# Decay distances on ScalarE, and two projections by column halves that end tile by tile with the norm

**Profile.** One profiled execution on the slowest core, in us unless ns is written; L12 is line 12 of the kernel. 1 busy time (PEld: TensorE's weight loads), 2 busy tenths in 40 slices (PEclk: granted clock), 3 DMA queues, 4 the chain that ended last, 5 costly groups with the idle time before them and its releaser, 6 DMA issues. The chain is left out here.

```text
span 3825.7 us, 48456 instructions
## 1 busy us (share of the span) xinstructions
PE 3491.9 (91%) x17860; PEld 2906.4 (76%) x17860; DVE 2741.4 (72%) x3129; ACT 1965.4 (51%) x2530; POOL 703.6 (18%) x605
## 2 busy tenths in 40 slices
PE   4989999899869999999999996889899988879998
PEld 2769999777758888888888883667688766768876
DVE  5777777586569999999999995867676245753323
ACT  4533434322258888888888883356222133742322
POOL 1007767000001001001001002066000012820000
PEclk8989999999979999999999998899899999999999
DMA  5326011375369999999999994611466222013321
GB/s 172 113 101 252 12 40 40 128 247 184 111 249 363 390 375 377 389 376 377 388 376 375 391 376 184 201 32 62 125 200 190 90 80 49 34 50 100 95 91 66
DMA packets 284966, 751.06 MB, mean 196 GB/s; under 512 B 35528, under 2 KB 161160, under 8 KB 231802
## 3 DMA queue, kind: packets, MB, share of 16 engines
q1 hardware_dynamic: 271436, 694.43, 50.4%
q0 software_dynamic: 8480, 36.71, 2.7%
q10 hardware_dynamic: 4896, 17.83, 1.1%
HBM read 697.40 MB, written 57.01 MB: 197 GB/s over the span
## 5 line engine op out<-in xcount | busy, mean ns | idle before, releaser
L2297 DVE TENSOR_TENSOR ex_WP_lo<-ex_W,ex_WP_hi 128x2048 fp32r<-128x2048 f32 x408 | 918.9, 2286 | 44.6 <-ACT ex_WP_hi L2221 43.3
L2221 ACT CAST ex_WP_hi<-ex_W 128x2048 fp32r<-128x2048 f32 x408 | 766.9, 1910 | 197.8 <-PE PS L73 163.6
L71 PE MATMUL PS<-ex_WP_hi,ex_xT_hi 128*128 128x512 f32 x1056 | 418.8, 397 | 11.3 <-DVE ex_xT_lo L2306 5.9
L73 PE MATMUL PS<-ex_WP_hi,ex_xT_lo 128*128 128x512 f32 x1056 | 412.4, 391 | 0.0
L72 PE MATMUL PS<-ex_WP_lo,ex_xT_hi 128*128 128x512 f32 x1056 | 411.9, 390 | 0.0
L2139 POOL COPY r_idc<-r_idx 128x1 uint32 x33 | 74.1, 2244 | 1044.6 <-PE PS L2152 1044.6
L71 PEld LDWEIGHTS PS<-ex_WP_hi,ex_xT_hi 128*128 128x128 f32 x1056 | 198.9, 188 | 64.2 <-issue 25.1
L71 PE MATMUL PS<-ex_WP_hi,ex_aT_hi 128*128 128x512 f32 x576 | 230.0, 399 | 10.1 <-DVE ex_aT_lo L2306 5.3
L73 PEld LDWEIGHTS PS<-ex_WP_hi,ex_xT_lo 128*128 128x128 f32 x1056 | 198.7, 188 | 42.4
L72 PEld LDWEIGHTS PS<-ex_WP_lo,ex_xT_hi 128*128 128x128 f32 x1056 | 199.0, 188 | 39.3
L73 PE MATMUL PS<-ex_WP_hi,ex_aT_lo 128*128 128x512 f32 x576 | 226.3, 393 | 0.0
(11 more groups left out here) (633 smaller groups left out, 8618.4 us busy)
## 6 DMA issues: line engine op xcount, KB each, us to landing
ex_W<-in_w_gate SPq DMA_DIRECT2D x136, 1024.0 KB, 7.2
ex_W<-in_w_up SPq DMA_DIRECT2D x136, 1024.0 KB, 7.6
ex_W<-in_w_down SPq DMA_DIRECT2D x136, 1024.0 KB, 7.9
ringb<-in_w_gu SPq DMA_DIRECT2D x88, 512.0 KB, 4.1
ringb<-in_w_mod SPq DMA_DIRECT2D x72, 512.0 KB, 4.6
ringa<-in_w_mod SPq DMA_DIRECT2D x56, 512.0 KB, 4.8
s_ybuf<-x_sb SPq DMA_DIRECT2D x3, 8192.0 KB, 26.9
ringb<-in_w_down SPq DMA_DIRECT2D x44, 512.0 KB, 3.5
```

The lines of the kernel that those rows point to most:

```text
L71: nc.tensor.matmul(out, lhs.hi, rhs.hi, start=start, stop=False)
L73: return nc.tensor.matmul(out, lhs.lo, rhs.hi, start=False, stop=stop)
L2221: nc.scalar.copy(WP.hi[:, c % RP], W[:, c % RAW]).then_inc(s["hi"], 1)
L2297: nc.vector.tensor_tensor(WP.lo[:, c % RP], W[:, c % RAW], WP.hi[:, c % RP].bitcast(F32), ALU.subtract).then_inc(s["lo"][c % RP], 1)
```

**Old kernel.**

- time, median of 3 executions: 3828.26 us (3827.76 to 3831.4)
- the profiled execution's own time: 3827.75 us
- its span in the profile: 3825.7 us
- TensorE matmul busy: 3491.9 us (91%)
- TensorE weight loads busy: 2906.4 us (76%)
- VectorE busy: 2741.4 us (72%)
- ScalarE busy: 1965.4 us (51%)
- GpSimd busy: 703.6 us (18%)
- mean granted clock of TensorE: 0.957 of full speed

**Reference program.**

```python
# first block, in each chunk of each head
gc = jnp.cumsum(blocks(log_g), axis=-1)
decay = jnp.exp(jnp.where(incl, gc[..., :, None] - gc[..., None, :], -jnp.inf))
lower = jnp.where(strict, bc[..., :, None] * kk * decay, 0.0)
...
# second block
for l in range(2):
    h = rms_norm(x, g_attn[l]) * (1 + sc_a) + sh_a
    proj = h @ w_in[l]
    ...                                        # three kinds of attention give y
    x = x + gt_a * (y @ w_o[l])
    h = rms_norm(x, g_ffn[l]) * (1 + sc_f) + sh_f
    gate, up = split_cols(h @ w_gu[l], (FFN_HIDDEN, FFN_HIDDEN))
    x = x + gt_f * ((jax.nn.silu(gate) * up) @ w_down[l])
return rms_norm(x, g_final)
```

**Modification.** The distance of the sums leaves VectorE: ScalarE's absolute value now takes the column as its bias, one head of 128 columns at a time. The down projection uses the same stage as the output projection, by halves of 512 columns. In both, the last pieces of the second half run tile by tile (`by_tiles`). The square of the first half is taken earlier, and each tile's root, scaling, transposition and split (`TileNorm`), or its final scaling and store (`TileOut`), follow that tile. The stages n3, n2 and the last row norm are gone, and the first piece of the next projection is split by GpSimd within the stage. Unchanged lines and the bodies of the two removed stages are left out below.

```diff
+class TileRoots:
+    sems = ["nsq", "nsb", "nsr", "nrt", "nrs"]
+    def __init__(self, nc, g, junk):
+        self.nc, self.g, self.junk = nc, g, junk
+    def tiles(self, st):
+        self.s = st.s
+        self.rs = st.sb("nrs", [P, NT])
+        self.bias = st.sb("nsb", [P, NT])
+        self.half = st.sb("nsh", [P, NT])
+    def first_square(self, act, t):
+        if t:
+            act.wait_ge(self.s["nsq"], t)
+        self.nc.scalar.activation(self.junk, self.g.x[:, t, 0:BANK], ACT.Square, accum_out=self.half[:, t:t + 1]).then_inc(self.s["nsq"], 1)
+    def first_bias(self, dve):
+        dve.wait_ge(self.s["nsq"], NT)
+        self.nc.vector.tensor_scalar(self.bias[:, :], self.half[:, :], 1.0 / D, EPS, ALU.mult, ALU.add).then_inc(self.s["nsb"], 1)
+    def root(self, act, t):
+        nc, g, s = self.nc, self.g, self.s
+        if t == 0:
+            act.wait_ge(s["nsq"], NT)
+        nc.scalar.activation(self.junk, g.x[:, t, BANK:D], ACT.Square, accum_out=g.ss[:, t:t + 1]).then_inc(s["nsr"], 1)
+        act.wait_ge(s["nsr"], t + 1)
+        act.wait_ge(s["nsb"], 1)
+        nc.scalar.activation(g.root[:, t:t + 1], g.ss[:, t:t + 1], ACT.Sqrt, bias=self.bias[:, t:t + 1], scale=1.0 / D).then_inc(s["nrt"], 1)
+    def reciprocal(self, dve, t):
+        dve.wait_ge(self.s["nrt"], t + 1)
+        self.nc.vector.reciprocal(self.rs[:, t:t + 1], self.g.root[:, t:t + 1]).then_inc(self.s["nrs"], 1)
+        dve.wait_ge(self.s["nrs"], t + 1)
+    def load(self, sp):
+        pass
+    def sync(self, sp):
+        pass
+class TileNorm(TileRoots):
+    sems = TileRoots.sems + ["nxn", "ntr", "nfa", "nfd", "nhi", "nlo"]
+    HALF = KD // 2
+    def __init__(self, nc, g, gain, shift, dst, banks, lent, junk):
+        TileRoots.__init__(self, nc, g, junk)
+        self.gain, self.shift, self.dst, self.banks = gain, shift, dst, banks
+        self.xn = lent[:, 0:2 * D].rearrange("p (b n) -> p b n", n=D)
+        self.full = lent[:, 2 * D:4 * D].rearrange("p (b k n) -> p b k n", b=2, n=P)
+    def column(self, t, k):
+        return self.g.PS[:, self.banks[t][k // self.HALF], (k % self.HALF) * P:(k % self.HALF + 1) * P]
+    def low(self, t):
+        return slice(None), slice(0, self.HALF), slice(t * P, (t + 1) * P)
+    def high(self, t):
+        return slice(None), slice(self.HALF, KD), slice(t * P, (t + 1) * P)
+    def turn(self, pe, t):
+        pe.wait_ge(self.s["nxn"], t + 1)
+        if t >= 2:
+            pe.wait_ge(self.s["nfa"], t - 1)
+            pe.wait_ge(self.s["nfd"], t - 1)
+        for n in range(KD):
+            k = n // 2 + self.HALF * (n % 2)
+            last = self.nc.tensor.transpose(self.column(t, k), self.xn[:, t % 2, k::KD], self.g.ident[:, :])
+        last.then_inc(self.s["ntr"], 1)
+    def scaled(self, dve, t):
+        self.reciprocal(dve, t)
+        if t >= 2:
+            dve.wait_ge(self.s["ntr"], t - 1)
+        self.nc.vector.tensor_scalar(self.xn[:, t % 2, :], self.g.x[:, t, :], self.rs[:, t:t + 1], None, ALU.mult).then_inc(self.s["nxn"], 1)
+    def columns_act(self, act, t):
+        nc, s, full = self.nc, self.s, self.full[:, t % 2]
+        act.wait_ge(s["ntr"], t + 1)
+        if t >= 2:
+            act.wait_ge(s["nlo"], 2 * (t - 1))
+        for k in range(self.HALF):
+            last = nc.scalar.activation(full[:, k, :], self.column(t, k), ACT.Identity, scale=self.gain[:, k:k + 1], bias=self.shift[:, k:k + 1])
+        last.then_inc(s["nfa"], 1)
+        act.wait_ge(s["nfd"], t + 1)
+        nc.scalar.copy(self.dst.hi[self.high(t)], full[:, self.HALF:KD, :]).then_inc(s["nhi"], 1)
+        act.wait_ge(s["nfa"], t + 1)
+        nc.scalar.copy(self.dst.hi[self.low(t)], full[:, 0:self.HALF, :]).then_inc(s["nhi"], 1)
+    def columns_dve(self, dve, t):
+        nc, s, full = self.nc, self.s, self.full[:, t % 2]
+        dve.wait_ge(s["ntr"], t + 1)
+        if t >= 2:
+            dve.wait_ge(s["nlo"], 2 * (t - 1))
+        for k in range(self.HALF, KD):
+            last = nc.vector.tensor_scalar(full[:, k, :], self.column(t, k), self.gain[:, k:k + 1], self.shift[:, k:k + 1], ALU.mult, ALU.add)
+        last.then_inc(s["nfd"], 1)
+    def lows(self, dve, t):
+        nc, s, full = self.nc, self.s, self.full[:, t % 2]
+        for i, (at, part) in enumerate(((self.high(t), full[:, self.HALF:KD, :]), (self.low(t), full[:, 0:self.HALF, :]))):
+            dve.wait_ge(s["nhi"], 2 * t + i + 1)
+            nc.vector.tensor_tensor(self.dst.lo[at], part, self.dst.hi[at].bitcast(F32), ALU.subtract).then_inc(s["nlo"], 1)
+    def before_act(self, act, t):
+        if t:
+            self.columns_act(act, t - 1)
+    def act(self, act, t):
+        self.root(act, t)
+        if t == NT - 1:
+            self.columns_act(act, t)
+    def before_dve(self, dve, t):
+        if t:
+            self.columns_dve(dve, t - 1)
+    def dve(self, dve, t):
+        if t:
+            self.lows(dve, t - 1)
+        self.scaled(dve, t)
+        if t == NT - 1:
+            self.columns_dve(dve, t)
+            self.lows(dve, t)
+class TileOut(TileRoots):
...
+    def act(self, act, t):
+        self.root(act, t)
+    def dve(self, dve, t):
+        self.reciprocal(dve, t)
+        if t == 0:
+            dve.wait_ge(self.s["nld"], 16)
+        self.nc.vector.scalar_tensor_tensor(out=self.g.x[:, t, :], in0=self.g.x[:, t, :], scalar=self.rs[:, t:t + 1], in1=self.gr,
+                                            op0=ALU.mult, op1=ALU.mult).then_inc(self.s["nout"], 1)
+    def load(self, sp):
+        sp.dma_start(self.gr, self.gain_row.rearrange("(o n) -> o n", o=1).to_broadcast([P, D])).then_inc(self.s["nld"], 16)
+    def sync(self, sp):
+        for t in range(NT):
+            sp.wait_ge(self.s["nout"], t + 1)
+            sp.dma_start(self.out[:, t, :], self.g.x[:, t, :]).then_inc(self.s["nst"], 16)
+        sp.wait_ge(self.s["nst"], 16 * NT)
...
+                 banks=None, last_loads=None, first=None, ahead=None, norm=None, RP=4, ahead_after=None):
...
+    TP = min(RP, npc)
...
         def chunks_after(p):
             c, rest = divmod(p - npc - RP + 2, npc)
+            if norm:
+                return [n for n in range(nchunks) if p == min(NP - 1, n * npc + npc + RP - 1)]
...
+                if ahead_after is not None:
+                    consumed(pool, ahead_after)
...
-            for p in range(NP):
+            def by_tiles(c):
+                for t in range(tiles):
+                    n = c * tiles + t
+                    for q in range(npc - TP, npc):
+                        p = c * npc + q
+                        if t == 0:
+                            pe.wait_ge(s["done"], stream.at[p] + 1 - pre)
+                        if n >= banks and q == 0:
+                            pe.wait_ge(s["dve"], n - banks + 1)
+                        w = split(p)
+                        for h in range(2):
+                            k = 2 * q + h
+                            last = matmul3(nc, like(g.PS[:, n % banks:n % banks + 1, :], w.hi)[:, 0], lhs(k, t), w[:, h], k == 0, k == kc - 1)
+                        if q == npc - 1:
+                            last.then_inc(s["mm"], 1)
+                        elif t == tiles - 1:
+                            last.then_inc(s["piece"], 1)
+                        if mods and t == 0:
+                            mods.reduces(pe, stream, p)
+                        if t and q == npc - 2:
+                            pe.wait_ge(s["dve"], n)
+                            norm.turn(pe, t - 1)
+                pe.wait_ge(s["dve"], (c + 1) * tiles)
+                norm.turn(pe, tiles - 1)
+            for p in range(NP - TP if norm else NP):
...
+            if norm:
+                by_tiles(nchunks - 1)
...
+                        if norm and c < nchunks - 1:
+                            act.wait_ge(s["t"], c * tiles + t + 1)
+                            norm.first_square(act, t)
...
+            if norm:
+                for t in range(tiles):
+                    norm.before_act(act, t)
+                    act.wait_ge(s["t"], (nchunks - 1) * tiles + t + 1)
+                    norm.act(act, t)
...
+                            if norm and c == nchunks - 1:
+                                if t == 0:
+                                    norm.first_bias(dve)
+                                norm.before_dve(dve, t)
...
+                            if norm and c == nchunks - 1:
+                                norm.dve(dve, t)
...
-                act.wait_ge(s["dif"], 4 * n + b + 1)
-                nc.scalar.activation(E[:, b], E[:, b], ACT.Abs).then_inc(s["abs"], 1)
+                d, h = b // 2, b % 2
+                act.wait_ge(s["ld"], 32 * (n + 1))
+                for j in range(4):
+                    last = nc.scalar.activation(E[:, b, j, :], E[:, b, j, :], ACT.Abs, scale=-1.0, bias=col(n, 1, d, h, j))
+                last.then_inc(s["abs"], 1)
...
-            def distance(n):
-                dve.wait_ge(s["ld"], 32 * (n + 1))
```

(102 more changed lines are left out.)

**Outcome.** The kernel now needs 0.96% less time.

The changed kernel takes 3792.72 us in the median of 4 executions (3791.27 to 3795.74), the kernel before 3828.32 us: a ratio of 0.9904 (95% interval 0.9891 to 0.9917). The profiled execution has a span of 3789.4 us where it was 3825.7 us.

What follows compares the result with a forecast made beforehand. The prediction took TensorE as the limit in every changed stage, with only its waiting time counting. Scan -3, norms -8 and end -8 us summed to -19 us: 3809 us, between 3797 and 3822.

Steps and rivals of the forecast that it cites:

- the scan: Scan with its distances moved from VectorE to ScalarE: forecast at -3 us.
- the three norms: Norm stages behind both output projections and the first down projection: 19 us for 22 each, -8 us over three.
- the end: From the last gating to the final store: gain row loaded early, each tile finished by itself, about -8 us.
- TensorE's waits for VectorE's subtraction: In the scan, TensorE's products wait for VectorE, 8.1 and 2.7 us in sum; about 5 to be given back.
- longer chain on ScalarE in the first step: First scan step: each absolute value splits into four and nothing covers it, about +2 us.
- What stands behind the last matmul: Per norm, one tile's gating, adding, square, root, scaling, eight transpositions, small columns and two splits: about 10 us.
- the 22 us before: Per norm in the kernel before, TensorE's waits and transpositions: 66 us over three, 22 each.
- The other three tiles' transpositions: Per norm, transpositions of three tiles placed between matmuls: 5 us.
- The waits between tiles: Per norm, TensorE waiting for VectorE, which also serves lows and late sums: about 4 us.
- The counterargument: VectorE falls behind, TensorE stands 12 us per norm, scan's ScalarE chain costs 5: about 3836 us; slower given 0.06.

**Why the prediction was right in direction and too small.**

The kernel took 35.6 us less where 19 were forecast. By the traces 14.1 us came from the scan, 16.0 from the three norms and 7.4 from the end; the prediction had 3, 8 and 8. It said that TensorE bounds all the stages that change and that only its waits count. That held for the scan and the norms: what was gained is waits of TensorE, and the slow products behind them.

**The scan was forecast at -3 us and gave 14: this is the step that failed.** The prediction read 8.1 and 2.7 us of TensorE's waits for VectorE's subtraction and granted back only about 5 of them, without a reason, less 2 for a longer chain on ScalarE in the first step. In fact all 10.8 us went, and some 4.5 more that hung on them. In the first step TensorE had stood 5.22 us; the 32 products behind it took 5.46 us where they take 3.84 behind the later, shorter waits, at a granted clock of 0.68 in that stretch, between its two levels of 1.2 and 2.4 GHz. After the change there is no such wait, the products take 3.74 us and the granted clock there is 1.00, the upper level. Together this gave 7.1 us in the first step. Each of four later steps gave 2.0: a wait of 1.35 us with what it left behind, and 0.43 of a wait ahead of the transpositions of the last levels (1.64 before, 1.21 now). The price in the first step was somewhat smaller than forecast: the second wait there grew from 0.95 to 2.54 us, and counted from the scan's first product the chain of levels runs 1.2 us later.

Nor was VectorE's work what the waits came from. The prediction took the four operations of 6.58 us as they stood and did not ask why they took so long, at 0.69 us each. With the distances put back on VectorE the kernel took 3809.0 us, 16.3 more; with GpSimd held as well while they ran it took 3791.4, as with them on ScalarE, and four of them fell from 6.31 to 2.45 us. **The main cause of the scan's gain is that VectorE no longer contends with GpSimd**; that VectorE has less work is not. The Trainium skill, "SBUF — State Buffer", section "Who interferes with whom", says that VectorE shares one pair of SBUF ports with GpSimd under an exclusive lock, and that an operation of VectorE with two inputs in SBUF can be blocked by one of GpSimd that reads SBUF. The distance has two such inputs, and these runs agree (6.31 against 2.45 us). VectorE's subtraction, with one input in PSUM, takes 0.69 us under GpSimd's products as well.

**The norms were forecast at -8 us and gave 16; here the size of two terms was off.** What stands behind the last matmul was right, about 10 us forecast and 9.8 measured, and so were the 22 us before. The other three tiles' transpositions were taken as 5 us from the separate stages, where eight take 1.7 us in the mean, and the first eight, behind an idle time, 1.97 at a granted clock near 0.52, close to the lower level. Between matmuls, at 1.00, eight took 1.04 to 1.13; only the first tile of the down projection, behind a wait of 2.68 us, took 1.94 at 0.50. So they came to 3.2 us in an output projection and 4.2 in the down projection. The waits between tiles were taken as 4 us; the down projection had 4.5, but the output projections only 2.5, for a tile of theirs gives TensorE 5.4 us of matmuls and covers VectorE's chain. Sums of 15.5, 18.5 and 15.5 us thus stand where the prediction had 19 each. The forecast of 3 us for each norm hid how unlike they are: the output projections gave 7.0 each, the down projection 2.0. That the hiding matters was shown directly: with all tiles' norms behind the last matmul the kernel took 3803.3 us, 10.6 more. By the traces that loss lies in the output projections, 5.0 and 4.3 us in the stretches that hold them; the down projection, with 4.1 us of matmuls to a tile, lost nothing.

**The end was forecast at -8 us and gave 7.4**, by the mechanism named: the gain row is there in time, and behind the last gating come one addition, half a square, a root, a reciprocal, a scaling of 1.28 us and a store, 7.5 us where it was 15.8.

The counterargument, that VectorE would fall behind tile by tile and TensorE stand 12 us per norm, did not come about: the waits between tiles came to 2.5 and 4.5 us. GpSimd's early split did slow VectorE once: beside it, in the first down projection, an operation on four columns is recorded with 2.37 us, where it takes 0.16 in the last down projection, which has no such split. What that cost TensorE was not tried.

**What to carry to other kernels.**

When an operation of VectorE takes two or three times its usual duration, look at GpSimd in the same stretch; the cure may be another engine, another place in the order, or a wait that keeps GpSimd out. When the work that a wait of TensorE hangs on goes away, give back the whole wait unless a row shows what else would hold TensorE, and price it with the slow products behind it. Finishing a row norm tile by tile paid here where the matmuls of one tile were long enough for the chain of gating, scaling, columns and splits beside them (5.4 us a tile), and gave nothing over the same norm behind the last matmul where they were not (4.1 us).

**What the runs showed of the hardware.**

In four of the five steps of the scan whose distances ran beside GpSimd's products, the two engines seem to have taken turns: a distance was recorded with up to 1.76 us and a product of GpSimd with up to 1.73, where they take 0.69 and 1.27 alone. In the first step GpSimd had work in a row from 304.28 to 316.0 us, its eight products at their usual 1.27 each, and a single distance that began at 307.91 did not end until 316.55: by these records VectorE got no turn between GpSimd's operations. Why it took turns in one case and not in the other was not tried. A wait that held GpSimd while VectorE subtracted, 2.4 us in the first step, cost the kernel nothing measurable, and TensorE's waits of 8.1 and 2.7 us came down to 0.1.
